# Attention steps: the first turned part ahead of the lift on ACT and ahead of the halves' addition on DVE

### Which function is being tuned?

```python
s = jnp.einsum('bqhd,bkhd->bhqk', qblk, k, preferred_element_type=jnp.float32) * scale
p = jax.nn.softmax(s, axis=-1).astype(v.dtype)
return jnp.einsum('bhqk,bkhd->bqhd', p, v)
```

### Which lines change?

In ACT's order the lift moves from ahead of the first turned high part to just behind it. In DVE's order the first turned low part moves from behind the halves' addition to ahead of it. Only steps that have a lift and an addition (every second one) run in another order; no instruction is added or taken away.

```diff
-DVE_STEP = (("beside", 0), ("unmix", 0), ("low", 0), ("sum", 0), ("max", 0), ("low", 1),
+DVE_STEP = (("beside", 0), ("low", 0), ("unmix", 0), ("sum", 0), ("max", 0), ("low", 1),
             ("max", 1), ("low", 2))
...
             for s in range(STEPS):
-                if s and mixed_in(s - 1):
-                    lift(*mixed_in(s - 1))
                 for c in range(3):
                     if 1 <= s <= FULL_TILES:
                         turned_high(tile(s - 1), c)
+                    if c == 0 and s and mixed_in(s - 1):
+                        lift(*mixed_in(s - 1))
                     if s < FULL_TILES:
                         exps(tile(s), c)
```

### Where does the old version spend its time?

How to read it: one execution, slowest core, us unless ns; L and a number is a source line. 1 busy time by engine, 2 the same in 40 slices (tenths; PEclk the granted TensorE clock), 3 DMA queues, 4 the chain that set the end, 5 groups by cost and what they waited for, 6 DMA issues and landing times.

```text
span 2147.4 us, 35961 instructions
## 1 busy us (share of the span) xinstructions
PE 2099.9 (98%) x13131; PEld 2030.1 (95%) x13131; DVE 1041.4 (48%) x2624; ACT 876.5 (41%) x2195; POOL 713.5 (33%) x691
## 2 busy tenths in 40 slices
PE   7999999999999999999999999999999999999997
PEld 5999889999999999999999998899999999999997
DVE  2450268888665677663152413888884111020313
ACT  2521368888721212113143214888885122121302
POOL 0023144454421333333410321445543214343252
PEclk9999999999999999999999999999999999999999
DMA  9640000000533333224246100000033111111132
GB/s 268 221 116 22 27 1 2 2 2 2 202 106 86 92 83 101 74 80 139 64 162 201 47 6 27 1 2 1 2 124 101 50 37 50 40 45 45 54 128 89
DMA packets 196446, 155.68 MB, mean 72 GB/s; under 512 B 12764, under 2 KB 188080, under 8 KB 195248
## 3 DMA queue, kind: packets, MB, share of 16 engines
q1 hardware_dynamic: 196272, 153.38, 23.5%
HBM read 124.89 MB, written 28.48 MB: 71 GB/s over the span
## 4 chain that ended last, share of the span: by engine, by line
PE 91%; DVE 3%; ACT 1%; issue 1%; POOL 0%; DVEq 0%; POOLq 0%; ACTq 0%
PE ps L1783 25%; PE ps L1785 25%; PE ps L1784 25%; PE ps L1996 6%; PE ps L2022 3%; PE ps L2023 3%; PE ps L2040 1%; PE ps L2000 1%; DVE mod_sums L1431 1%; PE ps L1810 0%; DVE probsT L1643 0%; PE ps L1801 0%; DVE branch_split L1703 0%; PE ps L1879 0%; DVE split_latent L1405 0%
## 5 line engine op out<-in xcount | busy, mean ns | idle before, releaser
L1783 PE MATMUL ps<-xn_high,split_br 128*128 128x384 f32 x1584 | 532.9, 336 | 0.0
L1784 PE MATMUL ps<-xn_low,split_br 128*128 128x384 f32 x1584 | 530.4, 335 | 0.0
L1785 PE MATMUL ps<-xn_high,split_br 128*128 128x384 f32 x1584 | 530.3, 335 | 0.0
L1107 ACT ACTIVATE sigmoids<-ps 128x384 f32<-128x384 f32 x144 | 70.4, 492 | 618.7 <-PE ps L1785 618.7
L1149 POOL TENSOR_TENSOR split_br<-raw,split_br 128x1024 fp32r<-128x1024 f32 x81 | 195.2, 2411 | 382.9 <-ACT split_br L812 382.9
L1784 PEld LDWEIGHTS ps<-xn_low,split_br 128*128 128x128 f32 x1584 | 298.3, 188 | 0.0
L1783 PEld LDWEIGHTS ps<-xn_high,split_br 128*128 128x128 f32 x1584 | 298.2, 188 | 0.0
L1785 PEld LDWEIGHTS ps<-xn_high,split_br 128*128 128x128 f32 x1584 | 298.2, 188 | 0.0
L1643 DVE TENSOR_TENSOR probsT<-ps,probsT 128x384 fp32r<-128x384 f32 x384 | 213.1, 555 | 71.3 <-ACT sum_inv_rows L992 36.7
L969 ACT ACTIVATE probs<-ps,negmax 128x384 f32<-128x384 f32 x384 | 223.9, 583 | 2.1 <-DVE negmax L1631 0.7
L985 ACT ACTIVATE probsT<-ps 128x384 fp32r<-128x384 f32 x384 | 188.4, 491 | 75.4 <-PE ps L1996 42.5
(11 more groups left out here) (238 smaller groups left out, 4091.0 us busy)
## 6 DMA issues: line engine op xcount, KB each, us to landing
raw<-in_w_in SPq DMA_DIRECT2D x74, 512.0 KB, 4.0
raw<-in_w_mod SPq DMA_DIRECT2D x48, 512.0 KB, 5.0
park_high<-xn_high SPq DMA_DIRECT2D x6, 1536.0 KB, 6.2
park_low<-xn_low SPq DMA_DIRECT2D x6, 1536.0 KB, 10.9
xn_high<-park_high SPq DMA_DIRECT2D x2, 4608.0 KB, 14.7
rows<-in_x_sample SPq DMA_DIRECT2D x16, 512.0 KB, 6.4
raw<-in_w_out SPq DMA_DIRECT2D x16, 512.0 KB, 6.9
rows_mid<-rows SPq DMA_DIRECT2D x9, 512.0 KB, 2.6
```

Source lines behind the costliest of these rows:

```text
L1783: mm(out, wh, xh, start=first, stop=False)
L1784: mm(out, wh, xl, start=False, stop=False)
L1785: return mm(out, wl, xh, start=False, stop=last)
```

### How long did it take before?

| | before |
|---|---|
| time, median of 3 runs (lowest to highest) | 2147.51 us (2147.48 to 2149.2) |
| the profiled execution: its own time / its span | 2149.23 us / 2147.4 us |
| PE busy | 2099.9 us (98%) |
| DVE busy | 1041.4 us (48%) |
| ACT busy | 876.5 us (41%) |
| L1643 DVE, low part of a turned part, mean of 384 | 555 ns |
| L985 ACT, high part of a turned part, mean of 384 | 491 ns |
| granted TensorE clock, mean share of full speed | 0.996 |

### Faster or slower?

Slower: a run takes 1.2% more time than it did.

| | before | changed |
|---|---|---|
| time, median of 4 runs each | 2147.76 us | 2174.2 us (2173.68 to 2174.54) |
| ratio, 95% interval | | 1.0121 [1.0109, 1.0133] |
| span of the profiled execution | 2147.4 us | 2171.9 us |
| granted TensorE clock, mean share of full speed | 0.996 | 0.996 |

The granted clock is the same, 0.996, so the time is not in the rate of TensorE.

The account below looks back on a forecast made before the run. TensorE, busy for 98% of the span, was taken as the bound. Products' 28.5 us, at most 3.1 us returned, some steps at 0.56, gave about 28 us net: 2147.5 + 28 = 2176 us, range 2164 to 2187.

Parts of the forecast that it names:

- Main cause: In odd steps the halves' addition, emptying the one PSUM bank of mixed values, comes later; the next first product starts 0.46 us late.
- There is hardly any slack: In the odd step shown, the addition ends 0.13 us ahead of the product; TensorE already waits in six places, 3.8 us.
- 62 products late by 0.46 us, 28.5 us: Of 64 additions, all but each layer's last have a product behind them on TensorE: 62 x 0.46 = 28.5 us lost.
- The lift, moved behind the high part, fits beside the low part on DVE.: On ACT, the moved lift runs while DVE does the low part (0.56 us); no loss was counted for it.
- The part of the sum that might come back: An earlier low part frees the turn's bank sooner, returning at most the 3.1 us for which turns wait on it.
- One chain for both halves of the change: In odd steps turn, high part (0.49 us), low part (0.56 us), addition and product follow in turn; product 0.46 us late.

### Why was the prediction right?

The prediction was 2176 us, slower, and the kernel took 2174.2 us (ratio 1.0121 [1.0109, 1.0133]). The main cause was named rightly, and the sum came out near partly because two of its errors cancelled.

**Main cause.** In every odd step the next group's first product on TensorE needs the single PSUM bank of mixed values, and the addition of the halves on DVE, which needs the lift (ACT's copy of one half), is what empties it. Before, the lift did not depend on the step's first turn, TensorE's transposes of probabilities: its mean start in the four kinds of odd step lies between 0.25 us ahead of the start of that turn and 0.55 us after it, and the addition started 0.88 to 1.24 us after it. The change puts both behind that turn and its high part (0.49 us on ACT), and the addition behind its low part (0.56 us on DVE) too. The addition then starts 0.56 to 0.80 us later in the mean, and TensorE, which was busy for 98% of the span, waits for it at the product or its weight load in 46 steps (12 before). Matched matmul by matmul between the two profiles, the delay gained at products is 17.6 of 24.5 us. Putting the addition off by two more small operations made the kernel 10 us slower still, with ACT's order untouched; putting the product later in TensorE's order, with that slowest order of ACT and DVE kept, removed the wait and 16.5 us.

**"There is hardly any slack", 62 products late by 0.46 us, 28.5 us.** This was the step that was sized wrongly. For the one step that it was read from, the forecast held: the product was to start 2.19 us after the first turn and started at 2.23. But that step was taken for all. The mean room from the end of the addition to the start of the product was 0.21 and 0.17 us in the second and fourth step of a head, 0.58 in the sixth and 0.92 in the eighth. In the sixth and eighth the lift mostly ran ahead of the first turn, beside query parts of TensorE, so that the addition came early, and in the eighth the prompt's score also lies ahead of the product. Two of the 62 products stand in a step that turns nothing and had 1.54 us of room. So the products lost 17.6 us, 0.38 each in 46 steps, and in the eighth step of every head but the last they lost nothing to this wait.

**"The lift, moved behind the high part, fits beside the low part on DVE."** True for the addition, but it overlooked who else stands behind the lift on ACT: the step's first exponentials. In the eighth step of a head a score part needs the bank that they read, and it fell behind by 0.53 us in each of 14 such steps, 7.5 us together. With the lift put back ahead of the high part in those steps alone, the excess fell from 26.4 to 18.95 us. This missing term, and 3.2 us at the matmul behind a product, made up for the 11 us that the products' term had too much. That the sum came near is luck to that extent.

**The part of the sum that might come back.** An earlier low part was to return at most 3.1 us of the turns' waits for it. The mechanism held, but in other places than the row that the 3.1 us were read from: that row is 3.1 us in 10 places in both profiles. The turns got back 2.4 us, of which 1.8 come from 16 third turns that had started 0.15 us after the end of the low part and now start 0.10 to 0.16 us sooner. With only the low part moved ahead the turns got back 2.4 us as well; with only the lift moved they got back nothing.

**One chain for both halves of the change.** The prediction put the loss down to DVE's order. With only the low part moved ahead of the addition the kernel lost 24.0 us, yet with only the lift moved behind the high part it lost 25.4: the addition needs the lift, so holding back either one holds back the addition. With only the lift moved, DVE sat idle for it 59 times, 53.1 us (12 times, 20.0 us, before). I had expected 10 to 19 us from that half, and was wrong.

The Trainium skill says in "Perfetto Trace Analysis", section "Identifying Performance Opportunities", that the same gap repeating on the engine that should be saturated can mean that there isn't enough SBUF or PSUM for the next tile. The trace agrees so far as the gap repeats in 46 odd steps and is ended by the emptying of the one bank; a second bank for mixed values was not tried.

### What carries over to other kernels?

Before moving work of a helper engine, ask which bank or buffer it sets free and when the full engine comes for it: work that can run while the full engine is busy with something else (here the lift, beside the step's first turn or ahead of it) should not be queued behind that something's result. Measure the room between release and next use in every kind of step; in this kernel its mean ran from 0.17 to 0.92 us within one head. And look at all that stands behind the moved instruction in its own queue, since the lift delayed the exponentials as well as the addition.

### What did the runs show of the hardware?

Two small operations of DVE put in front of the addition (records of 0.15 and 0.16 us, each with a gap of 0.03 to 0.04 us behind it) moved it by only 0.24 to 0.26 us. In that kernel the low part is recorded from 450.64 for 0.56 us, to 451.20, and the sum that follows it, which does not read its result, starts at 451.12. At all 128 places of that kernel the sum starts 0.08 to 0.09 us ahead of the recorded end of the low part, so adding up durations overstated the cost here:

```profile
450.64 0.56 DVE L1643 TENSOR_TENSOR probsT<-ps,probsT 128x384 fp32r<-128x384 f32 x1
...
451.12 0.15 DVE L1651 TENSOR_REDUCE rowsum<-partsum 128x1 f32<-128x3 f32 x1
451.30 0.16 DVE L1654 RECIPROCAL sum_inv<-rowsum 128x1 f32<-128x1 f32 x1
...
451.50 0.43 DVE L1664 TENSOR_TENSOR mixed_out<-ps,mixed_out 64x256 f32<-64x256 f32 x1
```

A stop of TensorE also cost a little beyond the wait: in the odd step shown above the product that had waited is recorded with 0.39 us, and the matmul behind it started 0.22 us after it (449.53 and 449.75), where the next followed in 0.12. In all 46 steps of the changed kernel with the wait that distance is 0.22 to 0.23 us, and in the 16 without it 0.12 to 0.13. Over all steps that was the 3.2 us at the line behind the product; why it is so was not tested.
